# Allocating the large on-chip buffers first, so that matmul operands share their offset modulo 512 bytes

### What does this kernel compute?

```python
proj = h @ w_in
...
gates = jax.nn.sigmoid(gate_logits.reshape(bsz, s_len, N_BRANCHES, D_MODEL))
return jnp.sum(gates * branch_out, axis=2) @ w_out
...
return (jax.nn.silu(h @ w_gate) * (h @ w_up)) @ w_down
```

### What does the change do?

The allocation order changes: the buffers that hold operands of dense products come first, the small ones after them. No instruction changes. Before, small buffers such as `PRM` (95 values per partition) and `POS` (2 values) lie ahead of `BIAS` and `ARENA`.

```diff
         X = sb("X", [P, TT, D])
         HN = placed("HN", [P, TT, D])
         HT = placed("HT", [P, KD, S])
+        BIAS = placed("BIAS", [P, 16, S])
+        ARENA = placed("ARENA", [P, 26112])
+        NF = placed("NF", [P, D])
+        SM8 = placed("SM8", [P, 1792])
+        DECAY_PARTS = over("DECAY_PARTS", "SM8", 1280, [512])
+        CST = sb("CST", [P, NC])
+        negident = sb("negident", [P, P])
+        STAT = sb("STAT", [P, 64])
         PRM = sb("PRM", [P, NP1])
-        CST = sb("CST", [P, NC])
-        NF = placed("NF", [P, D])
+        PICK = [placed(f"PICK{i}", [P, NH]) for i in range(2)]
+        PICK = [over(f"PICK_PARTS{i}", f"PICK{i}", 0, [NH]) for i in range(2)]
         RELB = sb("RELB", [32, 2 * NH])
         POS = sb("POS", [P, TT], I32)
-        BIAS = placed("BIAS", [P, 16, S])
-        STAT = sb("STAT", [P, 64])
-        SM8 = placed("SM8", [P, 1792])
-        DECAY_PARTS = over("DECAY_PARTS", "SM8", 1280, [512])
-        PICK = [placed(f"PICK{i}", [P, NH]) for i in range(2)]
-        PICK = [over(f"PICK_PARTS{i}", f"PICK{i}", 0, [NH]) for i in range(2)]
-        negident = sb("negident", [P, P])
         one_minus_mu = sb("one_minus_mu", [P, 11])
-        ARENA = placed("ARENA", [P, 26112])
```

### Where does the old version spend its time?

One profiled execution on the slowest core, in us unless ns is written; L12 is line 12 of the kernel. 1 busy time (PEld: TensorE's weight loads), 2 busy tenths in 40 slices (PEclk: granted clock), 3 DMA queues, 4 the chain that ended last, 5 costly groups with the idle time before them and its releaser, 6 DMA issues.

```text
span 950.3 us, 16840 instructions
## 1 busy us (share of the span) xinstructions
PE 929.6 (98%) x7117; PEld 823.6 (87%) x7117; DVE 589.5 (62%) x932; ACT 470.4 (49%) x707; POOL 62.5 (7%) x78
## 2 busy tenths in 40 slices
PE   6999999999999999999999999999999999999998
PEld 5999987787778789999988889888988799998886
DVE  4785445557678755555544669678867466655434
ACT  5654335546774445444443584456436454454331
POOL 1000000020002300000000000002350000000000
PEclk9999999999999999999999999999999999999999
DMA  9994552234446534444554433222000444555521
GB/s 354 205 362 174 195 199 95 90 139 149 142 187 250 194 135 177 178 177 178 186 189 172 190 128 119 89 89 90 4 2 13 167 178 177 188 186 206 210 98 45
DMA packets 14922, 149.86 MB, mean 158 GB/s; under 512 B 1712, under 2 KB 4144, under 8 KB 6272
## 3 DMA queue, kind: packets, MB, share of 16 engines
q1 hardware_dynamic: 12592, 139.65, 39.4%
q0 software_dynamic: 1296, 5.24, 2.9%
q10 hardware_dynamic: 960, 3.90, 1.1%
HBM read 144.59 MB, written 4.19 MB: 157 GB/s over the span
## 4 chain that ended last, share of the span: by engine, by line
PE 86%; DVE 5%; ACT 4%; issue 2%; POOL 1%; DVEq 0%; ACTq 0%; POOLq 0%
PE bank L685 67%; PE bank L642 4%; PE bank L1404 3%; DVE W_LOW L2241 1%; PE bank L815 1%; POOL HN L3125 1%; PE bank L856 1%; PE bank L893 1%; ACT W_HIGH L1666 1%; PE bank L1271 1%; DVE OUT_LOW L2241 0%; DVE X L2548 0%; PE bank L1165 0%; PE bank L651 0%; PE bank L822 0%
## 5 line engine op out<-in xcount | busy, mean ns | idle before, releaser
L2241 DVE TENSOR_TENSOR W_LOW<-weights,W_HIGH 128x2048 fp32r<-128x2048 f32 (+1 forms) x98 | 224.4, 2292 | 208.1 <-ACT W_HIGH L1666 208.1
L1666 ACT ACTIVATE W_HIGH<-weights 128x2048 fp32r<-128x2048 f32 (+1 forms) x98 | 186.7, 1907 | 258.6 <-PE bank L685 258.6
L685 PE MATMUL bank<-OVER_HT,W_HIGH 128*128 128x256 f32 x608 | 171.0, 281 | 0.2 <-DVE OVER_HN L2253 0.2
L685 PE MATMUL bank<-OVER_HT,W_LOW 128*128 128x256 f32 x608 | 170.5, 280 | 0.0
L685 PE MATMUL bank<-OVER_HN,W_HIGH 128*128 128x256 f32 x608 | 170.5, 280 | 0.0
L685 PEld LDWEIGHTS bank<-OVER_HT,W_HIGH 128*128 128x128 f32 x608 | 114.5, 188 | 0.8 <-issue 0.6
L685 PEld LDWEIGHTS bank<-OVER_HN,W_HIGH 128*128 128x128 f32 x608 | 114.5, 188 | 0.0
L685 PEld LDWEIGHTS bank<-OVER_HT,W_LOW 128*128 128x128 f32 x608 | 114.5, 188 | 0.0
L685 PE MATMUL bank<-W_LOW,HID_HIGH 128*128 128x512 f32 x200 | 77.9, 389 | 0.0
L685 PE MATMUL bank<-W_HIGH,HID_LOW 128*128 128x512 f32 x200 | 77.9, 389 | 0.0
L685 PE MATMUL bank<-W_HIGH,HID_HIGH 128*128 128x512 f32 x200 | 77.8, 389 | 0.0
(11 more groups left out here) (511 smaller groups left out, 1861.8 us busy)
## 6 DMA issues: line engine op xcount, KB each, us to landing
weights<-weights_dram SPq DMA_DIRECT2D x63, 2048.0 KB, 7.9
bias_rows_dram<-ARENA POOLq DMA_DIRECT2D x1, 3072.0 KB, 40.6
weights<-weights_dram SPq DMA_DIRECT2D x2, 1024.0 KB, 5.8
BIAS<-params_dram ACTq DMA_DIRECT2D x1, 1997.0 KB, 13.8
weights<-weights_dram SPq DMA_DIRECT2D x1, 1664.0 KB, 6.6
weights<-weights_dram SPq DMA_DIRECT2D x1, 1584.0 KB, 6.8
X<-x_dram ACTq DMA_DIRECT2D x2, 512.0 KB, 4.1
HT<-bias_rows_dram POOLq DMA_DIRECT2D x1, 1024.0 KB, 9.8
```

The source lines that it names most:

```text
L685: ins = pe.matmul(o, left[a][k], right[b][k], start=(first and k == 0 and a + b == 0), stop=(last and k == n - 1 and a == 1))
L1666: act.activation(like_source(piece_parts(k)[0], k), piece_source(k), ACT.Copy).then_inc(sem("pieces_high"), 1)
L2241: dve.tensor_tensor(low, piece_source(k), high.bitcast(F32), ALU.subtract)\
```

### How fast was the old version?

| what | value |
|---|---|
| time, median of 3 runs | 952.55 us (952.21 to 953.15) |
| the profiled execution: span | 950.3 us |
| PE (matmuls) busy | 929.6 us, 98% of the span |
| PEld (weight loads) busy | 823.6 us, 87% |
| DVE (VectorE) busy | 589.5 us, 62% |
| ACT (ScalarE) busy | 470.4 us, 49% |
| TensorE's granted clock, mean | 1.000 |

### Faster or slower?

Change in run time: +0.19%.

The changed kernel takes 953.98 us (median of 21 runs, 953.62 to 955.52), against 952.54 us for the kernel before in the same comparison. The ratio over all the runs is 1.0019, 95% interval 1.0013 to 1.0025: slower by about 0.2%, or 1.8 us; the medians lie 1.4 us apart. The profiled execution has a span of 952.2 us, 1.9 us more than before.

What follows compares the result with a forecast made beforehand. The prediction took TensorE to bound the kernel wherever the change acts. From 952.55 us it subtracted 3.5 us for 512-column matmuls and nothing for 256-column ones, giving 949.0 us, range 944.5 to 951.8 us.

Steps and rivals of the forecast that it cites:

- TensorE bounds the kernel, and the change can act only through how long its instructions take: Whole kernel: TensorE holds 86% of the chain that ended last; no instruction, byte or wait is removed.
- Unequal starts cost a 512-column matmul 4.4 ns: Gate products with unequal starts take 231.0 ns per matmul, branch products with equal ones 226.6 ns; unequal starts taken as cause.
- Some 790 of them, 3.5 us: 512-column matmuls with unequal starts in gates, first input, output, branch and down products: 4.4 ns each, 3.5 us won.
- the gates: Gate products: 384 of the some 790 512-column matmuls with unequal starts, each expected to win 4.4 ns.
- Equal starts bring no gain with 256 columns, so I expect nothing there: 256-column products: unequal pairs show means of 280 and 282 ns, the equal pair 283 ns; no change expected.
- The strongest way to the slow side is 2.5 ns on each of the 256-column products, ending at 955.2 us: Rival: equal starts cost 2,496 256-column products 6.2 us, less 3.5 us won; chance of any slower result 0.09.
- A start at 0 may suit TensorE better than 352: Way to the fast side, against the branch products' operands at 352; no size or chance of its own given.

Runs made afterwards that it cites:

- the four others: Changed kernel plus unused bytes: every operand at 352, 954.23 us; HT and HN at 160, 951.66 us; those at 256, 954.06 us; all at 0, 954.03 us.

### Why was the prediction wrong?

**The main cause.** Giving the stationary and the moving operand equal offsets helps matmuls of 512 columns and hurts those of 256, and the change equalised more than three times as many of the second kind (2,496 against some 790). In steady streams the start-to-start time of 512-column matmuls fell from 231 to 232 ns to 227 ns, that of 256-column ones rose from between 117.4 and 119.0 ns to 120 ns. Matched start by start, the 512-column groups won 2.4 us, and the 256-column ones lost 4.1 us: 1.37 and 2.11 us in the two feed-forward parts, 0.62 us in the first input product. With 0.2 us of a longer wait for VectorE at a normalisation that is the 1.9 us by which the span grew, 950.3 to 952.2 us. That the pair of offsets does this was shown by moving the token buffers HT and HN alone to 160 bytes past a multiple of 512: the feed-forward spacing fell from 120.0 to 117.3 and 117.4 ns, the 512-column products over the same buffers went back from 227 to 231 ns, and the kernel took 951.66 us against 954.03 us for the same kernel with the padding but equal offsets. The buffer FIRST, with the tokens of the first input product and the gates, was moved by itself in no run; for its products the pair is inferred from those over HT and HN.

**"TensorE bounds the kernel, and the change can act only through how long its instructions take": right.** Instructions and bytes are the same, the busy times of the other engines are within 0.1 us, and TensorE's matmul time grew by 2.3 us. Nor did work on the two other engines change the pace: in the first feed-forward part the spacing before was 118.6 to 118.7 ns whether VectorE, ScalarE, both or neither was at work, and after it was 119.9 to 120.1 ns.

**"Unequal starts cost a 512-column matmul 4.4 ns": right in size for a steady stream,** 4 to 5 ns in the first input product and in the output products. The rule is shown from both sides: with all operands at 352 the products over HT had 227 ns as with all at 0, and tokens at 160 beside weights at 0 gave 231 ns.

**"Some 790 of them, 3.5 us": too large by a third; 2.4 us came.** The term that failed is the gates. Their 384 matmuls were to win 1.7 us and won 0.59 us. They run in stretches of 10 to 23 between pieces of attention work, and with equal offsets about the first five to ten of each stretch still take 231 ns on average before the spacing settles at 227 ns. The price was read in a steady stretch, and applied to short ones. The count was loose too, though it cost little: by the code 56 of the 790 had equal offsets before (those of the first output product's low token part, of the branch's high weight part and 8 of the down products), but issued among unequal ones they too came 231 to 233 ns apart; and 12 in the second output product stay unequal after, since their tokens start 64 bytes into their buffer. Without the gates the forecast was 1.8 us, and 1.8 us came.

**"Equal starts bring no gain with 256 columns, so I expect nothing there": the step that decided it, and wrong.** Three means, 280 and 282 ns for unequal offsets and 283 ns for equal ones, were read as flat because they showed no gain. They were in order of loss: the equal pair was the slowest. 2.5 ns is 1% of one matmul's duration, but there are 2,496 of them, and there is hardly any slack, since TensorE is busy for 98% of the span. What was put at nothing cost 4.1 us. After the change, the products at 280 and 282 ns also showed 283 ns.

**"The strongest way to the slow side is 2.5 ns on each of the 256-column products, ending at 955.2 us": this is what happened,** in kind. In size the 2.5 ns holds for the second feed-forward part only (117.4 to 120.0 ns); in steady streams the first lost 1.35 ns and the first input product 0.95 ns. That made 4.1 us, not 6.2, and the kernel ended at 953.98 us. The mechanism deserved the sum, not the rival's sentence: the same rows that priced the gain priced the loss.

**"A start at 0 may suit TensorE better than 352": no.** With all operands at 352 the kernel took 954.23 us, with all at 0 and like padding 954.03 us, at spacings that agree within 0.3 ns.

**What stays open.** Why equal offsets slow one width and speed the other is not shown. The Trainium skill, in "TensorE: Matmul & The Clock Gate", section "Back-to-back issue gap", says that the spacing in a stream of weight loads and matmuls is set by both, pipelined. The runs agree in so far as the spacing follows the offset of one operand relative to the other (120.0 against 117.4 ns); that page has no word of offsets. Nor is it known which differences count: tokens 128 and 160 bytes past the weights, modulo 256, acted as unequal, 0 and 256 as equal; others were not tried in a long stream. And among unequal pairs the difference does not decide alone: in the first feed-forward part, tokens at 0 beside weights at 352 gave 118.6 ns, tokens at 160 beside weights at 0 gave 117.3 ns, though both are 160 bytes apart modulo 512. On 1,056 matmuls that is 1.4 us, and in the traces it is all that the layout with the two moved buffers wins over the kernel before in the feed-forward parts.

### What carries over to other kernels?

Where TensorE runs without a gap, a difference of 1% between two groups of like matmuls is a price, in whichever direction it points: multiply it by the count of each width before calling a row flat, and read it from the spacing of starts, since the durations of overlapped matmuls do not add up to time. Offsets of operands are worth setting product by product, not alike for all: here, of the differences tried, 512-column products want equal offsets modulo 256 bytes and 256-column ones unequal, and the layout that moved two token buffers by 160 bytes was 0.13% faster than the kernel before, where the uniform one was 0.19% slower. A price read in a long stream holds for a short one only after the stream has settled.

### What did the runs show that was not expected?

- The small matmuls at the start of the execution came 213 ns apart at first and 112 ns apart later. The step between the two lay at 11.8 us in the trace before, at 13.2 us in the one after, and at 12.5 to 14.3 us in the four others. The traces' record of TensorE's granted clock has its first entry, full speed (2.4 GHz), at just these times. Why the step moves is not known; between the kernels before and after it cost nothing, since the first dense product waits for its weights in both.
- A distance of 256 bytes between the operands' offsets acts as no distance (954.06 us, 120.0 ns), though the change was made modulo 512.
- With unequal offsets the spacing is not one number: the starts come mostly 115 to 120 ns apart in the second feed-forward part before, and the same pair of offsets gave 118.6 ns in the first feed-forward part and 117.4 ns in the second. With equal offsets they come 119 to 121 ns apart.
- The times scatter accordingly. The kernels with unequal feed-forward pairs ranged from 950.76 to 954.92 us (before) and 949.77 to 953.15 us (HT and HN at 160). Of those with equal pairs no run was under 953.62 us, and their medians lie within 0.4 us of their fastest runs. That one profiled execution may lie 2 us from the median has to be kept in mind when such traces are compared.
- Float32 products with both operands unsplit (HT with a weight slot, 240 matmuls) kept 215.9 ns between starts within a product with HT at 0, 160 or 256: not every kind of matmul feels the offsets.
